# A diffusion-backbone layer: the prompt's spatial gate through two PSUM banks, and its final norm shared between VectorE and GpSimd

**Profiler page.** The page is one execution under the profiler, slowest core; times in us unless marked ns, Lnnn a source line. Parts: engine busy times, 40 slices in busy tenths (PEclk is TensorE's granted clock), DMA queues, the critical chain, the costliest instruction groups (busy, mean ns, idle before and its releaser), DMA issues.

```text
span 754.6 us, 9536 instructions; the slowest of 8 cores (744.5 to 754.6 us)
## 1 busy us (share of the span) xinstructions
PE 631.0 (84%) x3100; PEld 281.6 (37%) x3100; DVE 470.5 (62%) x550; ACT 409.8 (54%) x505; POOL 144.4 (19%) x178
## 2 busy tenths in 40 slices
PE   0458659968759979999977989999699999999993
PEld 0122224436314324444433434446244444344441
DVE  1257977687994547959979769920233256789313
ACT  1547785679752558756595684223122267766212
POOL 2001001010100100221133300211001026975300
PEclk9997886867657869999999999999889999999997
DMA  8997517391693515793333344899517765999932
GB/s 188 226 245 164 87 29 112 57 144 25 142 217 143 88 24 85 112 155 68 57 56 56 56 70 77 187 164 167 91 16 115 122 99 92 205 189 171 169 54 111
DMA packets 23190, 87.45 MB, mean 116 GB/s; under 512 B 2789, under 2 KB 3045, under 8 KB 22120
## 3 DMA queue, kind: packets, MB, share of 16 engines
q0 software_dynamic: 18720, 63.58, 52.8%
q1 hardware_dynamic: 4424, 23.27, 9.7%
HBM read 144.11 MB, written 6.30 MB: 199 GB/s over the span
## 4 chain that ended last, share of the span: by engine, by line
PE 51%; DVE 19%; ACT 12%; issue 10%; DMA 6%; DVEq 0%; SPq 0%; POOL 0%; ACTq 0%; POOLq 0%
PE psum_all L746 11%; PE psum_all L795 10%; PE psum_all L891 5%; PE psum_all L543 5%; PE psum_all L678 3%; PE psum_all L877 3%; DVE ft_p L1654 3%; DVE ft L1593 3%; DMA sb_wring<-win 3%; PE psum_all L733 2%; DMA x<-xs 2%; PE psum_all L508 2%; DVE ft_p L1657 2%; PE psum_all L854 2%; PE psum_all L531 2%
## 5 line engine op out<-in xcount | busy, mean ns | idle before, releaser
L746 PE MATMUL psum_all<-h,sb_wring 128*128 128x512 bf16 x768 | 176.5, 387 | 15.4 <-DVE ft L1596 9.8
L746 PEld LDWEIGHTS psum_all<-h,sb_wring 128*128 128x128 bf16 x768 | 75.3, 99 | 113.5 <-issue 32.6
L1593 DVE SCALAR_TENSOR_TENSOR ft<-psum_all,sb_pp,ft 128x1008 f32<-128x1008 f32 x48 | 60.5, 1261 | 29.3 <-ACT ft L1210 29.2
L1210 ACT ACTIVATE ft<-psum_all,sb_pp 128x1024 f32<-128x1024 f32 x48 | 57.3, 1199 | 35.1 <-PE psum_all L746 34.8
L1596 DVE SCALAR_TENSOR_TENSOR ft<-psum_all,sb_pp,ft 128x1008 f32<-128x1008 f32 x48 | 60.8, 1267 | 5.0
L795 PE MATMUL psum_all<-hid,sb_wring 128*128 128x512 bf16 x264 | 59.5, 382 | 0.8 <-DVE hid L1583 0.8
L459 PE MATMUL psum_all<-sb_csil,sb_wring 128*128 128x2 bf16 x384 | 11.8, 164 | 41.0 <-DMA sb_wring<-wada 20.4
L1654 DVE SCALAR_TENSOR_TENSOR ft_p<-psum_all,sb_pp,ft_p 128x510 f32<-128x510 f32 x48 | 35.7, 743 | 16.2 <-ACT ft_p L1271 16.2
L354 POOL DMA_DIRECT2D sb_wring<-wup x36 | 20.0, 558 | 129.7 <-PE psum_all L678 55.8
L877 PE MATMUL psum_all<-h_p,sb_wring 128*128 128x512 bf16 x192 | 42.6, 379 | 1.4 <-DVE ft_p L1657 1.4
L877 PE MATMUL psum_all<-h_p,wring 128*128 128x512 bf16 x192 | 42.2, 379 | 1.6 <-DVE ft_p L1657 1.6
(11 more groups left out here) (191 smaller groups left out, 1074.0 us busy)
## 6 DMA issues: line engine op xcount, KB each, us to landing
sb_wring<-wup POOLq DMA_DIRECT2D x36, 512.0 KB, 7.7
sb_wring<-wada POOLq DMA_DIRECT2D x24, 512.0 KB, 13.7
x<-xs SPq DMA_DIRECT2D x4, 2048.0 KB, 17.5
sb_wring<-wdn POOLq DMA_DIRECT2D x20, 384.0 KB, 13.0
sb_wring<-win POOLq DMA_DIRECT2D x13, 512.0 KB, 6.9
wring<-wup POOLq DMA_DIRECT2D x12, 512.0 KB, 10.0
wring<-wdn POOLq DMA_DIRECT2D x12, 384.0 KB, 15.4
xres<-xs SPq DMA_DIRECT2D x4, 1024.0 KB, 18.0
```

The costliest lines, as they stand in the source:

```text
L746: ins = pe.matmul(ps[:, b + t, :], lhsT=wcol(s, k, h), rhs=h2[:, k, cols(t)], start=k == 0, stop=k == 7)
L1210: act.activation(out=ft[:, o, h, :], in_=wide(b), func=AF.Identity, bias=pp[:, pcols("fb", fc)], scale=pp[:, pcols("fw", 48 + fc)]).then_i ...
L1593: dve.scalar_tensor_tensor(out=sv[:, :, 1:64], in0=pv[:, :, 0:63], scalar=pp[:, pcols("fw", fc)], in1=sv[:, :, 1:64], op0=ALU.mult, op1=AL ...
```

**Old kernel.**

| | before |
|---|---|
| time, median of 3 runs | 753.23 us (751.57 to 753.35) |
| the profiled execution's own time | 756.21 us |
| its span on the slowest core (core 7) | 754.6 us |
| spans of the 8 cores | 744.5 to 754.6 us |
| granted TensorE clock, mean of die 0 and of die 1 | 0.917, 0.917 |
| busy: PE, DVE, ACT, POOL | 84%, 62%, 54%, 19% |
| chain that ended last: PE, DVE, ACT, issue, DMA | 51%, 19%, 12%, 10%, 6% |
| TensorE busy from 537 to 550 us | 5.33 of 13.00 us, granted clock 0.67 |
| TensorE busy from 550 to 563 us | 13.00 of 13.00 us, granted clock 0.94 |
| from 741 us to 755 us: PE, DVE, ACT busy | 1.79, 6.10, 3.16 us of 14.00 |

**Reference program.**

```python
def rms_norm(x, gain):
    y = x * lax.rsqrt(jnp.mean(x * x, axis=-1, keepdims=True) + EPS)
    return y * gain

def mixer(h, h0_fwd, h0_bwd, p):
    z = h @ p["w_in"]
    xr, yr, u, v = jnp.split(z, [512, 1024, 1536], axis=-1)
    ...
    o_lru = jax.nn.gelu(yr) * (hf + hb)
    u = jax.nn.gelu(u)
    vc = jax.nn.gelu(v).reshape(bsz, n // 128, 128, 4, 128)
    s = jnp.einsum("gpq,bnqgc->bnpgc", p["sgu_ws"], vc) + p["sgu_bs"].T[:, :, None]
    o_sgu = u * s.reshape(bsz, n, 512)
    o = jnp.concatenate([rms_norm(o_lru, p["g_lru"]), rms_norm(o_sgu, p["g_sgu"])], axis=-1)
    return o @ p["w_out"], hf[:, -1], hb[:, 0]

def layer(x, mod, h0_fwd, h0_bwd, p, grid):
    ...
    x = x + g1 * o
    h = rms_norm(x, p["norm2"]) * (1 + sc2) + sh2
    x = x + g2 * conv_ffn(h, p, grid)

y_prompt = rms_norm(xp, final_norm)
```

**Change tried.** In the gate the four groups alternate between banks 5 and 4. The sums of the LRU norm move behind down(4) on TensorE, and its Ln and Exp on ScalarE and its products on VectorE move accordingly, the products behind res_d(4). At the end a one-column Ln is written ahead of the last squares; Exp writes the factor to SBUF (rsf) instead of PSUM. Three of the eight last blocks are scaled by their gain on ScalarE (a Copy each) and multiplied by the factor on GpSimd, five stay on VectorE, and the stores become five: blocks 3-4, 0-1, 5-6, 2, 7.

```diff
+PPOOL = 3
...
@@ SyncE
-        for i in range(4):
-            sp.wait_ge(*v_fin.at(("p", 2 * i + 1)))
-            sp.dma_start(out=yp_d[:, 2 * i * T:(2 * i + 2) * T],
-                         in_=xres_p[:, 2 * i:2 * i + 2, :].rearrange("p k t -> p (k t)")).then_inc(*y_out.up(("p", i), 16))
+        for sg, k0, k1 in ((v_fin, 3, 5), (g_fin, 0, 2), (v_fin, 5, 7), (g_fin, 2, 3), (v_fin, 7, 8)):
+            sp.wait_ge(*sg.at(("p", k1 - 1)))
+            sp.dma_start(out=yp_d[:, k0 * T:k1 * T], in_=xres_p[:, k0:k1, :].rearrange("p k t -> p (k t)")).then_inc(
+                *y_out.up(("p", k0), 16))
...
@@ GpSimd, at the end
+        pool.wait_ge(*a_rstd.at(("f", "p")))
+        for k in range(PPOOL):
+            pool.wait_ge(*a_fin.at(("p", k)))
+            pool.tensor_tensor(out=xres_p[:, k, :], in0=xres_p[:, k, :], in1=rsf[:, 0:T], op=ALU.mult).then_inc(*g_fin.up(("p", k)))
...
@@ TensorE
         sums_f(1)
         down(3)
-        sums4("l", sql_p, 4)
         for g in range(4):
-            b = 5
+            b = 5 - g % 2
             bank(b, (v_os, ("p", g)))
...
         sums_f(2)
         down(4)
+        sums4("l", sql_p, 4)
         sums4("s", gv_p, 5)
         sums_f(3)
         down(5)
...
@@ ScalarE
         sq_f(2)
-        rstd(("l", "p"), (("l", "p"), 3), ps[:, 4, :], 512.0)
         for g in range(4):
...
         sq_f(3)
+        rstd(("l", "p"), (("l", "p"), 3), ps[:, 4, :], 512.0)
         rstd(("s", "p"), (("s", "p"), 3), ps[:, 5, :], 512.0)
...
+        act.activation(out=tmpl[:, 0:1], in_=pp[:, pcols("one")], func=AF.Ln).then_inc(*a_set.up("ln"))
         for k in range(8):
             act.wait_ge(*v_res.at(("p", "d", k)))
             act.activation(out=sqf_p[:, k, :], in_=xres_p[:, k, :], func=AF.Square).then_inc(*a_sq.up((("f", "p"), k)))
-        rstd(("f", "p"), (("f", "p"), 7), ps[:, 6, :], float(D))
+            if k < PPOOL:
+                act.activation(out=xres_p[:, k, :], in_=xres_p[:, k, :], func=AF.Copy, scale=pp[:, pcols("fnorm", k)]).then_inc(
+                    *a_fin.up(("p", k)))
+        act.wait_ge(*g_fin.at(7))
+        rstd(("f", "p"), (("f", "p"), 7), ps[:, 6, :], float(D), rsf[:, 0:T])
...
@@ VectorE
         res_d(1)
         res_d(2)
+        for g in range(4):
+            dve.wait_ge(*p_sgu.at(("p", g)))
+            dve.wait_ge(*a_gelu.at(("p", "u", g)))
+            dve.tensor_tensor(out=gu_p[:, g, :], in0=ps[:, 5 - g % 2, :], in1=gu_p[:, g, :], op=ALU.mult).then_inc(*v_os.up(("p", g)))
+        res_d(3)
+        res_d(4)
         dve.wait_ge(*a_rstd.at(("l", "p")))
         for m in range(4):
...
-        for g in range(4):
-            dve.wait_ge(*p_sgu.at(("p", g)))
-            dve.wait_ge(*a_gelu.at(("p", "u", g)))
-            dve.tensor_tensor(out=gu_p[:, g, :], in0=ps[:, 5, :], in1=gu_p[:, g, :], op=ALU.mult).then_inc(*v_os.up(("p", g)))
-        res_d(3)
-        res_d(4)
...
         dve.wait_ge(*a_rstd.at(("f", "p")))
-        for k in range(8):
-            dve.scalar_tensor_tensor(out=xres_p[:, k, :], in0=xres_p[:, k, :], scalar=pp[:, pcols("fnorm", k)], in1=ps[:, 6, :],
+        for k in range(PPOOL, 8):
+            dve.scalar_tensor_tensor(out=xres_p[:, k, :], in0=xres_p[:, k, :], scalar=pp[:, pcols("fnorm", k)], in1=rsf[:, 0:T],
                                      op0=ALU.mult, op1=ALU.mult).then_inc(*v_fin.up(("p", k)))
```

More of the change, by code:

```diff
@@ L303, in sync_program @@
                 *y_out.up(("s", i), 16))
-        for i in range(4):
-            sp.wait_ge(*v_fin.at(("p", 2 * i + 1)))
-            sp.dma_start(out=yp_d[:, 2 * i * T:(2 * i + 2) * T],
-                         in_=xres_p[:, 2 * i:2 * i + 2, :].rearrange("p k t -> p (k t)")).then_inc(*y_out.up(("p", i), 16))
+        for sg, k0, k1 in ((v_fin, 3, 5), (g_fin, 0, 2), (v_fin, 5, 7), (g_fin, 2, 3), (v_fin, 7, 8)):
+            sp.wait_ge(*sg.at(("p", k1 - 1)))
+            sp.dma_start(out=yp_d[:, k0 * T:k1 * T], in_=xres_p[:, k0:k1, :].rearrange("p k t -> p (k t)")).then_inc(
+                *y_out.up(("p", k0), 16))
         sp.wait_ge(*nst_out.at("nst"))
-        sp.wait_ge(*y_out.at(("p", 3)))
+        sp.wait_ge(*y_out.at(("p", 7)))
     wseq = [wada_d[u] for u in range(8)] + [win_d[0], win_d[1]] + [wada_d[u] for u in range(8, 12)]
```

**Estimate beforehand.** The chain of waits was taken to pass through the prompt's spatial gate, where TensorE mostly waits, and the kernel's end. 753.2 less 9.3 for the gate and 1.5 for the end gave 742.4 us, range 740.0 to 745.5.

**Effect.** Faster: a run takes 1.3% less time than it did.

| | before | after |
|---|---|---|
| time, median | 753.29 us (751.57 to 781.45, 4 runs) | 741.88 us (741.43 to 742.27, 4 runs) |
| ratio after to before, 95% interval | | 0.9871, 0.9854 to 0.9888 |
| profiled execution's own time, span (core) | 756.21, 754.6 us (7) | 742.27, 740.5 us (1) |
| down(3) ends to down(4) starts, 8 cores | 13.38 to 13.39 us | 3.53 to 3.55 us |
| down(3) ends to output projection starts, 8 cores | 36.56 to 37.34, median 36.63 us | 26.85 to 26.88, median 26.86 us |

A forecast was written before the change was run, and what follows sets the result against it.

The forecast's parts named there:

- down(4) starts 9.5 us earlier, the LRU sums come back for 0.88, down(4) itself is 0.7 shorter: net 9.3: Prompt's spatial gate: two banks and the norm moved back start down(4) near 540.8 instead of 550.27; net about 9.3 us.
- The norm runs under down(5) and is done about 3 us before it is needed: After the gate: the moved LRU norm runs under down(5), done about 3 us before the output projection asks for it.
- TensorE stays on the chain, so the gain survives: After the gate: TensorE stays on the chain of waits, so the gate's net 9.3 us was expected to survive.
- The wait for weights in the up-projection: Prompt's up-projection: reached earlier, it might wait for its weights and give the 9 us back; part of the slower case, about 755.
- The end brings 1.5 us: 1.3 from the table load and 0.2 from sharing the last products: End of kernel: the 1.28 us table load leaves the chain and sharing brings about 0.2; about 1.5 us in all.
- get shorter by sharing: Last products at the end: 5.35 us on VectorE alone, shortened by sharing; only about 0.2 us gained because of the store.
- how the kernel could end slower: Up-projection's weight wait gives 9 us back while GpSimd and VectorE slow each other by 3 us: about 755; slower, chance 0.02.
- the store moves at 395 GB/s without a gap: Final store at the end: already about 395 GB/s without a gap, 2.10 MB in 5.3 us, limiting sharing to about 0.2 us.

**Why the prediction was right, and where a term of it was wrong.**

The cause of the gain is the gate. Between down(3) and down(4) 13.38 us passed on every core, in which TensorE mostly waited for two things in series: the LRU norm's sums, table load, Ln, Exp and four products ahead of the first eviction, and then four trips through one bank. With the change it is 3.54 us, and from the end of down(3) to the output projection 26.86 us instead of 36.63. With the gate's part alone this stretch is again 26.86 us. So 9.77 us come from there, and the ratio of the times puts the whole gain at about 9.7.

- *In the gate, down(4) starts 9.5 us earlier, the LRU sums come back for 0.88, down(4) itself is 0.7 shorter: net 9.3.* Right, mechanism and size. On the profiled cores it starts 13.39 - 3.53 = 9.86 earlier, the two norms' sums take 1.73 where the one took 0.86 (0.87 come back), and down(4) takes 10.38 where it took 11.09 (0.71). That is 9.70, and 9.77 over all cores.
- *The norm runs under down(5) and is done about 3 us before it is needed.* Right: its last product ends 3.9 us before the output projection starts.
- *TensorE stays on the chain, so the gain survives.* Right: from the start of the output projection to the last matmul of the final sums it took 169.5 to 169.7 us before and 169.5 to 169.8 after, on all cores. The wait for weights in the up-projection, which the prediction named as a way to lose the gain, did not come.
- *How the two halves share the gain* was not forecast, and is not a sum. With the norm moved and one bank the stretch shrank by 4.77 us, with two banks and the norm ahead by 1.91, together 6.7, but both at once give 9.77. Of the 3.1 us that the sum lacks, 1.0 lie in the start of down(4) (0.3 of them a wait that only the run with the norm ahead had, since its second bank was down(4)'s own) and 2.0 in down(4) itself, and these go with TensorE's clock. Either half alone still leaves a stretch of short matmuls with waits between, and down(4) then takes 11.4 to 12.6 and 11.7 to 12.7 us; on the two profiled cores its first 4.6 us run at a granted clock near 0.5 (the 1.2 GHz level) though TensorE is busy throughout. With both it takes 10.38 on every core, all at full clock (2.4 GHz).
- *The end brings 1.5 us: 1.3 from the table load and 0.2 from sharing the last products.* Wrong in the second term; the end brought nothing. The table load did leave: Ln starts 0.10 us after the last matmul (728.65 against 728.55) and not 1.37 (744.38 against 743.01), 1.27 us gained. The Trainium skill, ScalarE: Activation LUTs, section What ACT_TABLE_LOAD costs, puts a switch of tables at about 2.66 us, a load of 1.28 and a drain of 1.38. These traces agree with the load (1.28 us); no drain shows in them, since taking the load away gave 1.27. But the sharing cost what the load had given. VectorE's products grew from 0.74 to 1.74 us while GpSimd ran and GpSimd's took 1.70, so the last product ended 7.87 us after the start of Ln and the last store was issued after 8.93; with VectorE alone on all eight blocks, and four stores, it is 6.84 and 7.25. From the release of ScalarE to the end of the span it took 11.9 us before, 11.9 after, and 10.4 without GpSimd's share. So sharing, with its five stores, costs about 1.5 us, where a gain of 0.2 was forecast.
- *The step that failed* is that the last products "get shorter by sharing". The only row behind it, 5.35 us for eight products, shows VectorE alone with one operand in PSUM; the change gives it both operands in SBUF beside a busy GpSimd, and its five products took 6.42 us. The prediction's sentence on how the kernel could end slower had named the slowing, at 3 us; it was 6.42 - 3.38 = 3.0, by the same five products with the factor read from PSUM. There GpSimd took 1.26 and VectorE 0.74 side by side, and the end took 11.2 us instead of 11.9: by these two executions the slowing is about half of the loss. The other half goes with the five stores, whose last is issued 7.5 us after the start of Ln though its products are ready after 5.76; that the number of stores is the reason is not shown. The prediction's other premise, that the store moves at 395 GB/s without a gap, came from the slowest core; on four of the eight it did not hold even before. The Trainium skill, SBUF — State Buffer, section Who interferes with whom, says that a VectorE instruction with two SBUF inputs contends with a GpSimd instruction that reads SBUF, and that one with at most one SBUF input, outside VectorE's two-port modes, does not; these runs agree with both halves (1.74 and 0.74 us).
- *The time itself*, 742.4 forecast and 741.88 measured, is closer than its terms, by luck: a gain of 10.8 was forecast, the ratio says 9.7, and the medians happen to lie 11.4 apart because the few runs before were slower than the 751.85 us that the same kernel took over 19 runs.

**What to carry to other kernels.**

Where two waits stand in series on the engine that bounds a stage, remove both before judging either: here moving the norm alone gave 4.8 us, the second bank alone 1.9, and both together 9.8, and only with both did TensorE's clock stay up. A norm's sums and its table load may be moved behind the next long block of matmuls if its product is not needed until later. Before giving GpSimd a share of VectorE's elementwise work, look where VectorE's operands lie: with both in SBUF the pair needed 6.4 us for eight blocks and VectorE alone 5.4. And count the stores: with the slowing undone the products were ready sooner, but the end was still slower than with VectorE alone and four stores.

**What the runs showed of the hardware.**

- With two SBUF operands on VectorE beside GpSimd, a product of 128x512 f32 went from 740 to 1744 ns on VectorE and from 1255 to 1705 ns on GpSimd. The three slowed products start 1.67 us apart ((735.78 - 730.77) / 3). Unslowed, VectorE starts one every 0.66 us and GpSimd one every 1.23, 1.89 together: the two slow each other, but not as if whole instructions ran strictly in turn.
- On the profiled cores TensorE's granted clock was 0.53 in the first 4.6 us of down(4), busy throughout, when the stretch ahead of it had a gap of 1.0 us before each of three groups (the norm moved, one bank), and 1.00 when it had a single gap of 0.4 us (the whole change).
- The final stores, 2.10 MB a core, moved at 340 to 430 GB/s on four cores of the kernel before, but for their first and last moments, and dipped to 197 to 262 on the other four, with the same issues at the same times after Ln. The dips are thus not tied to GpSimd's share, and what makes them was not tried.
- SyncE's issue of the last store took 0.33 us with four stores, 0.74 with five, and 1.2 with five whose products were ready sooner. Why was not tried.
